# Feed-forward tile 4 of a two-layer streaming encoder: from eight direct block products to seven folded ones

**Trace summary.** The page is one execution under the profiler, slowest core; times in us unless marked ns, Lnnn a source line. Parts: engine busy times, 40 slices in busy tenths (PEclk is TensorE's granted clock), DMA queues, the critical chain, the costliest instruction groups (busy, mean ns, idle before and its releaser), DMA issues.

```text
span 1518.1 us, 26167 instructions
## 1 busy us (share of the span) xinstructions
PE 1500.4 (99%) x10264; PEld 1411.2 (93%) x10264; DVE 965.0 (64%) x1660; ACT 608.3 (40%) x1113; POOL 405.1 (27%) x452
## 2 busy tenths in 40 slices
PE   9999999999999999999999999999999999999997
PEld 6889967999999999999988998689999999999997
DVE  3323677679895279973323247767898933899633
ACT  4322178236453135552232322762455521455420
POOL 3280020443222002222304500305342310122233
PEclk9999999999999999999999999999999999999999
DMA  5321255224343224312233212542333332232232
GB/s 210 115 80 56 84 182 189 72 75 139 109 139 105 75 84 139 112 58 82 74 104 122 87 42 98 210 147 75 111 112 131 111 111 78 98 138 100 64 95 70
DMA packets 44459, 162.59 MB, mean 107 GB/s; under 512 B 5792, under 2 KB 8256, under 8 KB 43264
## 3 DMA queue, kind: packets, MB, share of 16 engines
q1 hardware_dynamic: 39680, 129.70, 26.3%
q0 software_dynamic: 2464, 28.26, 4.9%
q10 hardware_dynamic: 2208, 3.15, 0.6%
HBM read 149.08 MB, written 30.88 MB: 119 GB/s over the span
## 4 chain that ended last, share of the span: by engine, by line
PE 80%; DVE 12%; issue 3%; ACT 3%; DMA 1%; POOL 0%; DVEq 0%; POOLq 0%; SPq 0%; ACTq 0%
PE PSUM L2114 26%; PE PSUM L2506 22%; PE PSUM L2164 14%; PE PSUM L2189 6%; PE PSUM L2578 5%; PE PSUM L2090 3%; DVE WL L1784 2%; DVE SUM L1777 1%; DVE XN L1789 1%; PE PSUM L2477 1%; DVE CT L1836 1%; ACT PS L1017 1%; DVE YL L1846 1%; DVE EXL L1784 1%; DVE RS L1366 1%
## 5 line engine op out<-in xcount | busy, mean ns | idle before, releaser
L1361 DVE TENSOR_TENSOR WL<-RAW,WH 128x1024 fp32r<-128x1024 f32 (+1 forms) x126 | 159.5, 1267 | 282.1 <-ACT WH L963 282.0
L963 ACT ACTIVATE WH<-RAW 128x1024 fp32r<-128x1024 f32 (+1 forms) x126 | 118.2, 940 | 417.8 <-PE PSUM L2114 253.6
L2506 PE MATMUL PSUM<-XNH,WH 128*128 128x320 f32 x536 | 166.8, 311 | 0.6 <-DVE WL L1784 0.6
L2506 PE MATMUL PSUM<-XNH,WL 128*128 128x320 f32 x536 | 165.5, 309 | 0.0
L2506 PE MATMUL PSUM<-XNL,WH 128*128 128x320 f32 x536 | 165.4, 309 | 0.0
L890 POOL COPY TAIL<-GP 128x2 f32 x44 | 27.5, 624 | 390.2 <-DVE GP L1883 346.6
L2164 PE MATMUL PSUM<-WH,XNH 128*128 128x512 f32 (+1 forms) x320 | 122.7, 383 | 0.0
L2164 PE MATMUL PSUM<-WL,XNH 128*128 128x512 f32 (+1 forms) x320 | 121.8, 381 | 0.0
L2164 PE MATMUL PSUM<-WH,XNL 128*128 128x512 f32 (+1 forms) x320 | 121.8, 381 | 0.0
L2114 PE MATMUL PSUM<-XNH,WH 128*128 128x320 f32 x528 | 121.6, 311 | 0.0
L2114 PE MATMUL PSUM<-XNH,WL 128*128 128x320 f32 x528 | 120.2, 309 | 0.0
(11 more groups left out here) (343 smaller groups left out, 3972.0 us busy)
## 6 DMA issues: line engine op xcount, KB each, us to landing
RAW<-w_gu SPq DMA_DIRECT2D x88, 512.0 KB, 4.3
RAW<-w_in SPq DMA_DIRECT2D x40, 512.0 KB, 3.6
RAW<-w_down SPq DMA_DIRECT2D x32, 384.0 KB, 3.1
RAW<-w_down SPq DMA_DIRECT2D x32, 320.0 KB, 2.9
CAK<-ca_kt SPq DMA_DIRECT2D x16, 512.0 KB, 5.1
CAV<-ca_v SPq DMA_DIRECT2D x16, 512.0 KB, 4.6
RAW<-w_out SPq DMA_DIRECT2D x16, 512.0 KB, 3.7
ca_kt_copy<-ca_kt POOLq DMA_DIRECT2D x16, 512.0 KB, 5.2
```

The lines of the kernel that those rows point to most:

```text
L963: nc.scalar.activation(WH[:, s, 0:width], RAW[:, s, 0:width], ACT.Copy).then_inc(hi_ready[s], 1)
L1361: nc.vector.tensor_tensor(WL[:, s, 0:width], RAW[:, s, 0:width], WH[:, s, 0:width].bitcast(F32), ALU.subtract).then_inc(lo_ready[s], 1)
L2506: last = nc.tensor.matmul(out, w[:, P * k:P * (k + 1)], x, start=start and k == 0 and p == 0, stop=stop and k == KT // 2 - 1 and p == 2)
```

**Old kernel.**

| | before |
|---|---|
| median of 3 runs (lowest, highest) | 1518.06 us (1516.83, 1518.98) |
| time of the profiled execution; its span | 1519.71 us; 1518.1 us |
| PE busy; PEld busy | 1500.4 us (99%); 1411.2 us (93%) |
| DVE busy | 965.0 us (64%) |
| ACT busy; POOL busy | 608.3 us (40%); 405.1 us (27%) |
| chain that ended last, by engine | PE 80%, DVE 12%, issue 3%, ACT 3% |
| mean granted clock of TensorE | 0.997 of full speed |

**Reference program.**

```python
D_MODEL, D_FF, CONV_W = 1024, 2816, 3          # 512 prompt frames + 8 streams x 16 frames = 640 frames

def rms_norm(x, g):
    y = x * lax.rsqrt(jnp.mean(x * x, axis=-1, keepdims=True) + EPS)
    return y * g

def conv_ffn(h, prev, w_gate, w_up, conv_w, conv_b, w_down):
    g = h @ w_gate
    u = h @ w_up
    l = g.shape[1]
    gp = jnp.concatenate([prev, g], axis=1)
    gc = conv_b
    for i in range(CONV_W):
        gc = gc + conv_w[i] * gp[:, i:i + l]
    y = (jax.nn.gelu(gc) * u) @ w_down
    return y, gp[:, -(CONV_W - 1):]
# in each layer: hp = hp + conv_ffn(rms_norm(hp, norm_ffn[l]), ...)
```

**Modification.** Tile 4 leaves the list of direct tiles. The frame differences are formed in the order t1, t2, t3, t4 and right behind tile 3's weights; their low parts, which were made inside the loop over tiles in the pass of tile 4, are made ahead of the loop, in the order t2, t1, t3, t4, between the low parts of tile 4's blocks. The differences, roundings and low parts themselves are the same ones.

```diff
-DIRECT = (3, 4, 21)
+DIRECT = (3, 21)
...
-FRAME_STEPS = tuple(range(KT)) + ("t1", "t3", "t2", "t4")
-FRAME_PARTS = ("b11", "b12", "b21", "b22", "t1", "t3", "t2", "t4")
+FRAME_STEPS = tuple(range(KT)) + ("t1", "t2", "t3", "t4")
+FRAME_PARTS = ("b11", "b12", "b21", "b22", "t2", "t1", "t3", "t4")
...
                 y_round(2)
-                block_round(PLAIN + 1, "a21")
-                frame_round("t1")
+                block_round(PLAIN + 1, "a11")
+                frame_round("t2")
                 take_gate_rows(PLAIN)
                 tap(PLAIN)
-                block_round(PLAIN + 1, "a22")
+                frame_round("t1")
+                block_round(PLAIN + 1, "s2")
+                block_round(PLAIN + 1, "s1")
                 frame_round("t3")
-                block_round(PLAIN + 1, "a11")
-                frame_round("t2")
-                block_round(PLAIN + 1, "a12")
+                take_up_rows(PLAIN)
+                block_round(PLAIN + 1, "s3")
                 frame_round("t4")
-                take_up_rows(PLAIN)
...
+                frame_sum("t2")
+                y_rest(2)
                 frame_sum("t3")
-                y_rest(2)
-                block_rest(PLAIN + 1, "a21")
-                frame_sum("t2")
-                block_rest(PLAIN + 1, "a22")
                 frame_sum("t4")
+                block_sum(PLAIN + 1, "s1")
+                block_sum(PLAIN + 1, "s2")
                 convolve(PLAIN)
                 block_rest(PLAIN + 1, "a11")
-                block_rest(PLAIN + 1, "a12")
+                frame_rest("t2")
+                block_rest(PLAIN + 1, "s2")
+                frame_rest("t1")
+                block_rest(PLAIN + 1, "s1")
+                block_sum(PLAIN + 1, "s3")
+                block_sum(PLAIN + 1, "s4")
+                frame_rest("t3")
+                block_rest(PLAIN + 1, "s3")
+                frame_rest("t4")
...
-                        if first:
-                            frame_rest("t1")
...
-                        if first:
-                            frame_rest("t3")
...
-                            if first:
-                                frame_rest("t2")
...
-                        if first:
-                            frame_rest("t4")
```

**Forecast.** PE bounds the kernel by share of span, but DVE's work equally ends the feed-forward first run; 7.4 us added less 3.9 absorbed leaves about 3 us a layer, 2 x 3 = 6 us: 1523.7 us, range 1516.5 to 1526.5.

**Effect.** Run time stayed within half a per cent, up by 0.4%.

The changed kernel is slower: 1524.15 us median (1524.03 to 1527.02) against 1518.06 us (1516.83 to 1519.71), a ratio of 1.004 with a 95% interval of 1.0029 to 1.0051, or 6.1 us. The execution that was profiled took 1527.02 us, the longest of its five, with a span of 1525.4 us; so its trace is read stage by stage, and not by its end.

A forecast was written before the change was run, and what follows sets the result against it.

The forecast's parts named there:

- DVE sets the end of the stage: Tile 3 to 10: DVE's work ends the run as much as PE's; DVE busy 12.20 of 12.50 us in folded tiles.
- What PE saves: Tile 4: one block product of twelve matmuls leaves PE, 1.76 us in a layer, 3.5 us in two.
- What DVE gets: Tile 4: four block sums and three low parts, 4.2 us, and seven PSUM additions, 3.2 us; 7.4 us in a layer.
- What DVE's waiting absorbs: Around tile 5: 3.9 us of DVE's waiting absorbs added work; none from there to the down projection, so about 3.5 us stay.
- stretched operations of the kernel before: First run: the old kernel may hide some DVE slack in them, so each layer loses about 3 us, not 3.5.
- The order: Frame differences and low parts, made sooner, let PE start tile 4's sums with small stalls, but give DVE nothing back.
- The other side: Six folded tiles make up DVE's lateness, or the last tile hides it: 1514.5 us; chance of over 0.2% faster 0.20.
- PE's stalls at the start of tile 4: At tile 4's sums: PE stalls of a microsecond or two, which the saved product covers.

**Why the prediction was right.**

The main cause: folding tile 4 takes 1.76 us off PE and puts about 7.2 us on DVE in each layer, in a stage whose end DVE already set and in which it had 3.9 us of waiting to spare. The stage from the feed-forward norm to the down projection grew by 3.30 us in the first layer and 3.03 in the second, and the kernel by 6.1 us (1518.06 to 1524.15). That it is DVE's time is shown by two runs: with four of DVE's operations cut short by 1.2 us each in a layer, the changed kernel came back to 1517.39 us; and with 4 us of work in a layer given to DVE alone in the kernel before, nothing folded and nothing moved, that one took 1525.40 us.

*DVE sets the end of the stage.* This was read from the first matmul of the down projection, which waited for a low part that DVE made, and from a folded tile in which DVE is busy 12.20 of 12.50 us. Both readings held. The runs put the two paces apart: DVE needs 12.53 us for a folded tile and PE 12.33, seen in the changed kernel with DVE's frame low parts and convolution steps cut short. The Trainium skill, in "Perfetto Trace Analysis", section "Identifying the Most-Contended Engine", has the engine with the highest occupancy taken for the bottleneck, TensorE being judged by its useful arithmetic or its weight loads and not by the busy time of its matmuls. Over the whole span of the kernel before that names TensorE (weight loads 93%, DVE 64%), which is the wrong engine for this change. From 360 to 470 us it still names TensorE there (108.71 against 102.86 of 110 us), though DVE set the end, and it agrees only with the trace of the changed kernel, where DVE is busy 107.49 us and the weight loads 103.68.

*What PE saves.* 1.76 us in a layer were forecast from twelve matmuls at 0.147 us, and DVE was to hide them. With DVE's frame low parts and convolution steps cut short in both kernels, PE's saving is 1.42 us in the stage's end and 0.34 in a wait for the down weights, 1.76 together.

*What DVE gets.* 7.4 us in a layer were forecast from row lengths, four sums, three low parts and seven additions. By the growth of the stage and the waits of DVE that are gone from it, it got 3.30 + 3.9 = 7.2 us in the first layer and 3.03 + 4.1 = 7.1 in the second. DVE's busy time in the whole execution rose by 14.8 us, but only 272.53 - 259.11 = 13.4 of them lie in the two stages, so that half of 14.8 is 7.4 is luck. The Trainium skill, in "VectorE: DVE Perf Modes", section "The TRN2 errata — SBUF-src ops pay a fixed extra latency per instruction", gives (N + 151) / 0.96 ns for an fp32 addition of two tensors, 691 ns for 512 columns; the trace has 0.68 and 0.69 us and agrees. But such operations start 0.60 us apart, and it was the spacing that the sum needed.

*What DVE's waiting absorbs.* 3.9 us were found around tile 5, and none behind it. In the changed kernel DVE has no wait from 360 us to the down projection, so all of it is used up: 7.4 - 3.9 = 3.5 us were to stay, and 3.30 and 3.03 did. The prediction took off a little more for stretched operations of the kernel before. They are in the trace: at tile 4 two of DVE's operations last 1.79 and 0.93 us where others of 512 columns last 0.68, 1.4 us in all. But the changed kernel has a stretched one too, of 1.77 us, so only 0.3 us of this are gained.

*The order.* The prediction held the new order of the frame parts for harmless and of no use to DVE. With the order alone, tile 4 still direct, the kernel took 1518.65 us beside 1518.45 in the kernel before. It did give DVE 1.4 us more of waiting at tiles 4 and 5, 5.3 instead of 3.9, but nothing of it reached the down projection.

*The other side.* The rival was that the six folded tiles behind make up DVE's lateness, or the last tile hides it, for 1514.5 us. They don't: 0.85 us more of DVE work in each of five tiles of the kernel before moved the down projection by 4 us, and in the changed kernel its first matmul still waits for DVE's low part.

*What was off.* PE's stalls at the start of tile 4 were put at a microsecond or two, covered by the saved product. They came to 3.0 us in tile 4 alone by the starts of its matmuls, the longest 1.5 us for the third sum's low part, more than the 1.76 us saved. It cost the forecast nothing, since the down projection waits for DVE either way. Later expectations did miss: relieved by 4.8 us a layer at tile 4 only, the changed kernel should have reached 1514.5 us and reached 1517.39, and relieved in the folded tiles too, 1513.7 and reached 1516.33. In the first of the two the stage was 0.85 us shorter in the first layer than in the kernel before, and not 1.76. PE had kept a stall of 0.7 us at tile 4's first product, and DVE, whose spare time ended in waits for ACT and PE at tile 4, set the pace for one tile more, at 12.53 us against PE's 12.33.

How much of PE's saving would reach the whole time with DVE out of the way stays open: 2.8 us by the two stages, 2.0 us by the medians and 1.1 by the means, with intervals that overlap.

**What to carry to other kernels.**

An exchange of matmuls for vector work is priced on both engines, in the stage where it happens: count the spare time of the receiving engine between the change and the next place where the others wait for it, not its share of the span. Here an engine at 64% of the span had 3.9 us of spare time before that place, and 7.4 us were put on it. And spare time did not add up along the run of tiles: it was lost at the first wait for another engine. 4.8 us less of DVE work at tile 4 left the stage of the kernel before as long as it was (137.83 us against 137.84), so relief has to come in the tiles that set the pace.

**What was not expected of the hardware.**

DVE's records overlap: successive fp32 subtractions of 512 columns have lengths of 0.69 us and start 0.60 us apart, those of 1280 columns 1.48 and 1.40. A sum of lengths overstates what DVE needs by some 0.08 us for each operation.

The start of an execution varies by about 2 us, ahead of anything that the kernels do differently: DVE's first-layer reciprocal starts at 327.6 to 327.9 us in four of the eight traces (the kernel before and the changed one among them) and at 325.7 to 326.1 in the other four (325.84 with the order alone). The first 325 us have a mean granted clock of 0.99 in the kernel before and the changed one and 1.00 with the order alone. A difference of 2 us is hardly seen in single executions here; by one stage of the traces it is seen to a few tenths.

DVE's long records lie beside GpSimd's multiplications. From POOL's timeline in the kernel before and in the changed one:

```profile
378.78 2.24 POOL L897 TENSOR_TENSOR YT<-UT,CT 128x512 f32<-128x512 f32 x1 [5.84 <-ACT CT L1197]
386.40 1.68 POOL L897 TENSOR_TENSOR YT<-UT,CT 128x512 f32<-128x512 f32 x1 [11.96 <-ACT CT L1197]
```

DVE's subtractions of 1.79 and 1.77 us start inside them, and POOL's own records are long too: one at 394.73 us in the kernel before lasts 1.28 us. With the order alone DVE has no long record at tile 4, and POOL's multiplication there lasts 6.00 us. Other operations of DVE lie beside a multiplication and are not long, and what decides it was not tried.

In the final product of the last layer, which the change doesn't touch, the profiled execution of the changed kernel, the longest of its five, shows one more wait. From PE's waits between 1433 and 1455 us:

```profile
PE PSUM L2578 <- DVE XNL L1898: 0.7, 1, 0.7
```

ACT's first five waits for the loads of the down weights add up to 9.3 us there and to 7.6 in the kernel before. With the low parts of t1 to t4 cut short the wait of PE is 0.5 us, and with the convolution steps shortened as well there is none, so it doesn't go with the folding alone. Why the loads come later was not tried.
